# Six taps of a depthwise convolution moved to ScalarE products and GpSimd sums

## The diff under test

In every block, six taps (numbers 19 to 24, in the last block 11 to 16) go to a new path. ScalarE writes the first product into a sum buffer (two of them, by block) and the other five into two alternating product buffers; GpSimd adds the five products to the sum; VectorE adds the sum to `A(i)` in `conv_finish`. PE does 6 taps in place of 7 (the last block keeps 14). VectorE's taps per block go from 22 to 17, and from 15 to 9 in the last. ScalarE's sigmoid and weight copies for the next block stand behind the third product, and in the last block `conv_finish` of the block before stands behind tap 9.

```diff
-PE_TAPS, PE_TAPS_LAST = 7, 14
+PE_TAPS, PE_TAPS_LAST, POOL_TAPS = 6, 14, 6
...
+        def pool_acc(i):
+            return f(POOL_SUM + i % 2 * L)
+        def pool_prod(n):
+            return f(POOL_PROD + n % 2 * L)
+        def pool_tap(i, n):
+            return TAPS - pe_taps(i) - POOL_TAPS + n
...
             down(1)
+            for i in range(CB):
+                for n in range(1, POOL_TAPS):
+                    pool.wait_ge(prod_new, POOL_TAPS * i + n + 1)
+                    wait(pool, prod_used, (POOL_TAPS - 1) * i + n - 1)
+                    pool.tensor_tensor(pool_acc(i), pool_acc(i), pool_prod((POOL_TAPS - 1) * i + n - 1), ADD).then_inc(prod_used, 1)
...
                 copy(f(TAP2), U[i % 2][:, 1:L + 1], V[:, V_WDW + CB + i:V_WDW + CB + i + 1]).then_inc(start_in, 1)
-                if 2 <= i + 1 < CB:
-                    sigmoid(i + 1)
-                    weights_for(i + 1)
+                for n in range(POOL_TAPS):
+                    t = pool_tap(i, n)
+                    m = (POOL_TAPS - 1) * i + n - 1
+                    if n:
+                        wait(act, prod_used, m - 1)
+                    elif i >= 2:
+                        act.wait_ge(conv_free, i - 1)
+                    copy(pool_prod(m) if n else pool_acc(i), U[i % 2][:, t:t + L],
+                         V[:, V_WDW + t * CB + i:V_WDW + t * CB + i + 1]).then_inc(prod_new, 1)
+                    if n == 2 and 2 <= i + 1 < CB:
+                        sigmoid(i + 1)
+                        weights_for(i + 1)
...
                 if i >= 2:
                     dve.wait_ge(conv_done, i - 1)
+                    dve.wait_ge(prod_new, POOL_TAPS * (i - 1))
...
                 dve.wait_ge(conv_done, i + 1)
-                dve.tensor_tensor(A(i), A(i), conv_out(i), ADD).then_inc(conv_free, 1)
+                chain(dve.tensor_tensor(A(i), A(i), conv_out(i), ADD))
+                dve.wait_ge(prod_used, (POOL_TAPS - 1) * (i + 1))
+                dve.tensor_tensor(A(i), A(i), pool_acc(i), ADD).then_inc(conv_free, 1)
...
-                for t in range(2, TAPS - pe_taps(i)):
+                for t in range(2, pool_tap(i, 0)):
...
-                    if t == 12 and i:
+                    if t == (12 if i < CB - 1 else 9) and i:
                         conv_finish(i - 1)
```

More of the change, by code:

```diff
@@ L94 @@
 X_RES, X_RES_LATE = (15872, 44544), 0
-SIG, TAP2, CONV_SUM, TAP_DIAGS, CONV_U = 8192, 9216, 10240, 15872, 28160
+SIG, TAP2, CONV_SUM, TAP_DIAGS, CONV_U, POOL_SUM, POOL_PROD = 8192, 9216, 10240, 15872, 28160, 31232, 33280
 NEXT_H = (44544, 19968)
@@ L316, in build @@
             sem("tap_mid"), sem("tap_g"), sem("tap_v"), sem("silu_g"), sem("g_new"), sem("g_out"), sem("g_hi"), sem("g_lo"))
+        prod_new, prod_used = sem("prod_new"), sem("prod_used")
         sig_ready, u_ready, diag_in, start_in, taps_done, conv_done, conv_free, conv_sum = (
```

## The computation

```python
CONV_WIDTH = 31

def conformer_conv(h, w_pw1, b_pw1, w_dw, b_dw, g_ln, b_ln, w_pw2, b_pw2):
    u = h @ w_pw1 + b_pw1
    a, g = jnp.split(u, 2, axis=-1)
    u = a * jax.nn.sigmoid(g)
    u = depthwise_conv(u, w_dw) + b_dw       # 31 taps over positions, each channel by itself
    u = jax.nn.silu(layernorm(u, g_ln, b_ln))
    return u @ w_pw2 + b_pw2
```

## Baseline

| | |
|---|---|
| median of 3 runs | 2709.15 us (2703.23 to 2711.56) |
| profiled execution | 2706.82 us, span 2705.0 us, granted PE clock 0.967 |
| busy share of the span | PE 95%, VectorE (DVE) 72%, ScalarE (ACT) 42%, GpSimd (POOL) 33% |
| VectorE taps, line 1874 | 169 of 128x1024, 1277 ns each, 203.4 us busy |
| PE taps, line 2416 | 252 matmul passes of 512 columns from 1589.9 to 1836.1 us |
| share of the chain that ended last, whole span | PE 76%, VectorE 17% (line 1874: 7%) |

### Its profile

How to read it: one execution, slowest core, us unless ns; L and a number is a source line. 1 busy time by engine, 2 the same in 40 slices (tenths; PEclk the granted TensorE clock), 3 DMA queues, 4 the chain that set the end, 5 groups by cost and what they waited for, 6 DMA issues and landing times.

```text
span 2705.0 us, 31548 instructions
## 1 busy us (share of the span) xinstructions
PE 2574.6 (95%) x11674; PEld 2089.2 (77%) x11674; DVE 1948.2 (72%) x2071; ACT 1141.0 (42%) x1776; POOL 902.1 (33%) x590
## 2 busy tenths in 40 slices
PE   6789999999899999999999989997899999999997
PEld 5667888888687788888888866655787888888886
DVE  5826686867636999999436379997269999995352
ACT  2223444444533555555434232223435555554341
POOL 0801485862021566564001100000134675640001
PEclk9889999999999999999999999996999999999999
DMA  6400232331332222222645310001031222227362
GB/s 256 156 32 22 84 126 93 124 101 39 113 118 77 71 85 87 86 78 102 215 135 173 112 43 32 32 31 62 7 119 55 86 78 86 82 83 225 108 210 81
DMA packets 102356, 263.97 MB, mean 98 GB/s; under 512 B 11088, under 2 KB 12368, under 8 KB 102224
## 3 DMA queue, kind: packets, MB, share of 16 engines
q1 hardware_dynamic: 84496, 201.85, 22.1%
q0 software_dynamic: 11520, 41.95, 4.9%
q10 hardware_dynamic: 6208, 18.42, 1.8%
HBM read 218.13 MB, written 44.04 MB: 97 GB/s over the span
## 4 chain that ended last, share of the span: by engine, by line
PE 76%; DVE 17%; issue 4%; ACT 2%; DMA 1%; POOL 1%; POOLq 0%; ACTq 0%; DVEq 0%; SPq 0%
PE psum L1949 23%; PE psum L1951 22%; PE psum L1950 22%; DVE low L1874 7%; PE psum L2125 2%; PE psum L2200 1%; PE psum L2114 1%; PE psum L2115 1%; PE psum L1983 1%; DVE weights_f32r L1588 1%; DVE acts_f32r L1375 1%; PE psum L2398 1%; DMA low<-ctx_t 1%; DVE small L1503 1%; PE psum L2208 1%
## 5 line engine op out<-in xcount | busy, mean ns | idle before, releaser
L1949 PE MATMUL psum<-acts_f32r,weights_f32r 128*128 128x512 f32 x1760 | 702.5, 399 | 27.0 <-DVE acts_f32r L1375 10.2
L1951 PE MATMUL psum<-acts_f32r,weights_f32r 128*128 128x512 f32 x1760 | 693.1, 394 | 0.0
L1950 PE MATMUL psum<-acts_f32r,weights_f32r 128*128 128x512 f32 x1760 | 692.9, 394 | 0.0
L695 POOL TENSOR_TENSOR low<-low 128x512 f32<-128x512 f32 x70 | 101.5, 1451 | 1117.2 <-ACT low L992 1113.6
L778 ACT ACTIVATE weights_f32r<-low 128x512 fp32r<-128x512 f32 (+1 forms) x498 | 328.7, 669 | 339.9 <-PE psum L1951 261.0
L1949 PEld LDWEIGHTS psum<-acts_f32r,weights_f32r 128*128 128x128 f32 x1760 | 335.8, 191 | 105.0 <-DVE acts_f32r L1375 13.4
L1951 PEld LDWEIGHTS psum<-acts_f32r,weights_f32r 128*128 128x128 f32 x1760 | 334.8, 190 | 71.4
L1950 PEld LDWEIGHTS psum<-acts_f32r,weights_f32r 128*128 128x128 f32 x1760 | 335.5, 191 | 70.0 <-issue 1.9
L1721 DVE TENSOR_TENSOR weights_f32r<-low,weights_f32r 128x512 fp32r<-128x512 f32 x264 | 380.0, 1484 | 0.1
L1728 DVE TENSOR_TENSOR weights_f32r<-low,weights_f32r 128x512 fp32r<-128x512 f32 x176 | 124.5, 712 | 238.2 <-ACT weights_f32r L778 235.2
L722 POOL TENSOR_TENSOR low<-low 128x512 f32<-128x512 f32 x150 | 265.5, 1770 | 39.8 <-DVE acts_f32r L1706 29.3
(11 more groups left out here) (196 smaller groups left out, 4717.3 us busy)
## 6 DMA issues: line engine op xcount, KB each, us to landing
low<-units SPq DMA_DIRECT2D x134, 512.0 KB, 4.1
low<-units SPq DMA_DIRECT2D x176, 256.0 KB, 3.7
set<-mod_w POOLq DMA_DIRECT2D x80, 512.0 KB, 3.9
gated<-low SPq DMA_DIRECT2D x44, 512.0 KB, 2.6
low<-gated SPq DMA_DIRECT2D x88, 256.0 KB, 4.2
residual<-low SPq DMA_DIRECT2D x48, 256.0 KB, 2.0
acts<-mod_w ACTq DMA_DIRECT2D x8, 1024.0 KB, 16.1
low<-x_t SPq DMA_DIRECT2D x4, 1024.0 KB, 27.8
```

The costliest lines, as they stand in the source:

```text
L695: pool.tensor_tensor(acc, first, ring(n), ADD).then_inc(sq_added, 1)
L1949: pe.matmul(out, wl, xh, start=first, stop=False, skip_group_check=continued)
L1950: pe.matmul(out, wh, xl, start=False, stop=False, skip_group_check=continued)
L1951: return pe.matmul(out, wh, xh, start=False, stop=last, skip_group_check=continued)
```

## Forecast, written ahead of the run

The prediction took VectorE to bound the convolution stage, PE close behind: -49 us of taps, +10 us of new adds, +88 us of hold-ups, less 12 us hidden, is +37 us, giving 2745 us (range 2715 to 2768).

## Timing with the edit

The edit cost 1.3% of the run time.

The change made the kernel slower: 2745.22 us (2741.6 to 2747.89, 4 runs) against 2710.36 us (4 runs), a ratio of 1.0133 with a 95% interval of 1.0118 to 1.0149. The prediction was 2745 us.

A forecast was written before the change was run, and what follows sets the result against it.

The forecast's parts named there:

- What bounds the stage: Conformer convolution: VectorE sets the 35.0 us block, busy 33.5 us, with PE close behind at 34.1 us.
- The terms of the sum: Conformer convolution, VectorE: taps -49 us, new adds +10, GpSimd hold-ups +88, giving +49; 12 us hidden leaves +37.
- The price of an add: Conformer convolution: each 1024-column GpSimd add holds up VectorE by about 2.2 us, 88 us for 40 adds.
- What was hidden: Conformer convolution: about 1.5 us a block of the hold-up falls into VectorE's waits and PSUM reads, 12 us.
- The rival: Conformer convolution: multiply-add taps pass beside GpSimd, PE sets the pace, 2.6 us a block gained, 2691 us; chance of faster 0.10.

## Afterwards

### Why the prediction was right

The change made the kernel 1.33% slower (1.0118 to 1.0149) because its 40 GpSimd adds held up VectorE, the engine that set the pace of the convolution stage, by about 77 us, 1.9 us each, while it took only 49 us of taps off VectorE and gave it 10 us of new adds.

- **What bounds the stage.** The prediction read VectorE as the bound, with PE close behind. That held: the stage grew by 37.0 us and VectorE's busy time in it by 37.1 us, while PE's 28 passes fewer bought nothing. With the seventh tap back on PE and one GpSimd add fewer a block, the kernel took 2732.31 us, and its stage was 11.7 us shorter than the changed kernel's.
- **The terms of the sum.** The prediction took 41 taps off VectorE at 1.20 us, -49 us, added eight adds of GpSimd's sum, +10 us, and charged 88 us for GpSimd's adds less 12 us that fall beside PSUM reads and waits, 76 us. The taps left on VectorE take 154.4 us where nothing holds them up (in a run with GpSimd's adds replaced by memsets), against 203.4 us before: -49 us. In the changed kernel they take 217.8 us, 63.4 us more; two adds at the blocks' ends and the weight subtractions take another 13.4 us more, so the adds cost 77 us.
- **The price of an add.** It was taken from another stage and another form: plain VectorE adds of 512 columns went from 0.68 to 1.78 us beside GpSimd's adds, so 1.1 us, doubled for 1024 columns. With 40 adds put alone into the kernel before, the time rose from 2704.75 to 2793.06 us, 2.2 us an add, and the stage by 85.0 us, 2.1 us an add; eleven taps took 23.9 us with five adds beside them and 13.2 us without.
- **What was hidden.** The prediction spread it evenly over the blocks, 1.5 us each, in waits and PSUM reads. In the trace it isn't even, and none of it is in waits. In four of the eight blocks all five adds run among the taps and cost 10.5 to 10.6 us, 2.1 us each: in the first, 17 taps take 31.0 us, where 17 x 1.20 would be 20.4. In the other four, the last three adds run into the end of the block before and the next gate. There one or two VectorE instructions that read PSUM (1.2 and 1.3 us) pass beside them untouched, and the five adds cost 9.3 us in two blocks and 8.1 us in two. That hides about 8 us in all, not 12.
- **How much of it was luck.** The mechanism was right; that the forecast came within 1 us was luck. The price was about 3 us too high over 40 adds (88 us against 85.0), what was hidden about 4 us too high, and the two errors cancel. The kernel before alone ranged from 2703.23 to 2711.79 us.
- **The other side.** The rival said that multiply-add taps pass beside GpSimd. They don't: taps reached 3432 ns beside an add. When GpSimd's adds were replaced by memsets, which read nothing, with all ScalarE products and waits kept (the six taps being left out of the result), no tap was above 1286 ns, PE set a period of 32.1 us a block, and the kernel took 2674.43 us. The rival's 2691 us was 17 us above that: about 4 us of it lie in the kernel before, which took 2704.75 us beside this run and 2709.15 us where the sum set out, and 12 us in the stage, which was 30.6 us shorter than before, where the rival's 2.6 us for each of seven blocks make 18.

So neither the hand-overs between the three engines nor ScalarE's extra work cost anything that can be seen: VectorE waited 13.9 us in the stage, against 14.2 us before. The loss is GpSimd's adds, which read SBUF, against VectorE instructions that read two SBUF tensors. That it is the reading was shown by what memsets left alone, and not by a GpSimd instruction that only reads.

### What to carry to other kernels

Work given to GpSimd is not free for a busy VectorE: count for every GpSimd add most of its own undisturbed time as lost to VectorE wherever VectorE runs instructions with two SBUF inputs, and move it only if VectorE sheds more than that (here an add of 1024 columns, 2.4 us undisturbed, cost 2.1 us among taps and 1.9 us on the average, and the tap that it stood for was worth 1.2 us). The price can be read from another stage of the same trace where both engines work: compare a VectorE line's slow instructions, with a GpSimd instruction beside them in the timeline, with its fast ones. The line's median shows the price only if most of its instructions meet one (of two such lines in the kernel before, one had 1776 ns at the median against 677 at the least, the other 1285 against 1282, with 2195 at the most). VectorE instructions with one input in PSUM passed beside GpSimd's adds, and VectorE instructions with two SBUF inputs passed beside its memsets.

### What the runs showed of the hardware that was not expected

- Memsets of 128x1024 on GpSimd took 0.95 us each, all but one, and left VectorE's taps alone (1273 to 1286 ns), while an add of the same size took 2.4 to 3.5 us and stopped them. They did not leave everything alone: VectorE's one copy of 128x1024 in the stage, which reads one SBUF tensor, took 950 ns in the run with memsets and 693 or 694 ns in the kernel before, in the changed kernel and with four adds a block, and the memset that began beside it took 1.38 us:

```profile
1627.93 0.95 DVE L1890 COPY low<-low 128x1024 f32<-128x1024 f32 x1
```

```profile
1628.39 1.38 POOL L780 MEMSET acts<- 128x1024 f32 x1
```

- Behind its waits PE ran at the lower clock: over the stage the granted clock was 0.89 in place of 0.96, and 0.99 with the memsets, where PE had no wait between 1640 and 1780 us. Behind a wait of 5.3 us the granted clock was 0.50 for 5 us, the 1.2 GHz level, and 0.97 in the 7 us that follow, nearly all at 2.4 GHz; the matmul passes first followed each other at 0.43 us and then at 0.23. In the kernel before, where no wait between 1640 and 1780 us was above 0.9 us, the clock of a block (1695 to 1730 us) was 1.00.

```profile
1688.07 0.77 PE L1976 MATMUL psum<-high_f32r,weights_f32r 128*128 128x512 f32 x1 [5.34 <-DVE acts L1873]
1688.63 0.63 PE L1977 MATMUL psum<-high_f32r,weights_f32r 128*128 128x512 f32 x1
1689.06 0.63 PE L1978 MATMUL psum<-high_f32r,weights_f32r 128*128 128x512 f32 x1
...
1694.10 0.39 PE L1976 MATMUL psum<-high_f32r,weights_f32r 128*128 128x512 f32 x1
1694.33 0.39 PE L1977 MATMUL psum<-high_f32r,weights_f32r 128*128 128x512 f32 x1
```

```profile
1688.00:1693.00 5.00, 4.93 (x12) 3.90 (x13) 5.00 (x5) 1.20 (x1) 0.00 (x0) 0.50 0.54 178
1693.00:1700.00 7.00, 7.00 (x32) 5.76 (x31) 5.61 (x6) 1.27 (x2) 0.00 (x0) 0.97 0.07 25
```

This is why PE's busy time hardly fell (250.42 to 248.33 us) with 28 passes fewer: the 288 passes of these lines that read `high_f32r`, which stand behind the gates, took 122.8 us in place of 113.4. It did not set the time, since VectorE in this stage waited for no PE instruction.
